# A hybrid decoder block on one core: the order of transpositions, logits and products with v inside an attention slot of the TensorE

**Profile.** One profiled execution on the slowest core, in us unless ns is written; L12 is line 12 of the kernel. 1 busy time (PEld: TensorE's weight loads), 2 busy tenths in 40 slices (PEclk: granted clock), 3 DMA queues, 4 the chain that ended last, 5 costly groups with the idle time before them and its releaser, 6 DMA issues.

```text
span 716.0 us, 9787 instructions
## 1 busy us (share of the span) xinstructions
PE 697.0 (97%) x3402; PEld 560.4 (78%) x3402; DVE 545.4 (76%) x852; ACT 380.6 (53%) x570; POOL 141.8 (20%) x114
## 2 busy tenths in 40 slices
PE   4999999999999999999999999999999999999998
PEld 4776888667666788788888888888888888888886
DVE  4368989988898947667667777876766866997895
ACT  6254655988878765633464343343343343654660
POOL 2000477944564402233410000000000000000000
PEclk9999999999999999999999999999999999999999
DMA  8731314211111141312234588656687547864552
GB/s 245 235 127 60 118 59 117 62 60 59 59 60 60 59 177 61 135 70 60 59 118 140 173 246 249 190 170 200 186 249 237 179 160 298 297 221 140 169 162 88
DMA packets 87554, 104.09 MB, mean 145 GB/s; under 512 B 6871, under 2 KB 65591, under 8 KB 87519
## 3 DMA queue, kind: packets, MB, share of 16 engines
q1 hardware_dynamic: 87375, 103.12, 45.9%
q10 hardware_dynamic: 144, 0.52, 0.2%
HBM read 87.10 MB, written 16.54 MB: 145 GB/s over the span
## 4 chain that ended last, share of the span: by engine, by line
PE 87%; ACT 7%; DVE 4%; issue 2%; DMA 1%; POOL 0%; DVEq 0%; ACTq 0%
PE bank L1767 75%; PE bank L1773 4%; PE bank L1787 2%; ACT tapped L1129 1%; ACT w_hi L934 1%; PE bank L1975 1%; DVE u_acc L622 1%; PE bank L2031 1%; PE bank L1951 1%; DVE xbcT L1427 1%; PE bank L1926 1%; DMA x_in<-in_x 1%; ACT prob L1052 1%; ACT dec L1099 0%; DVE prob L1406 0%
## 5 line engine op out<-in xcount | busy, mean ns | idle before, releaser
L1767 PE MATMUL bank<-h_hi,w_hi 128*128 128x512 f32 (+1 forms) x496 | 192.9, 389 | 0.0
L1767 PE MATMUL bank<-h_lo,w_hi 128*128 128x512 f32 (+1 forms) x496 | 189.9, 383 | 0.0
L1767 PE MATMUL bank<-h_hi,w_lo 128*128 128x512 f32 (+1 forms) x496 | 189.8, 383 | 0.0
L1767 PEld LDWEIGHTS bank<-h_hi,w_hi 128*128 128x128 f32 x496 | 93.2, 188 | 25.7 <-issue 7.8
L1621 DVE SCALAR_TENSOR_TENSOR f<-bank,prm,f 128x511 f32<-128x511 f32 x88 | 65.8, 748 | 60.7 <-ACT f L1182 55.2
L1767 PEld LDWEIGHTS bank<-h_hi,w_lo 128*128 128x128 f32 x496 | 93.2, 188 | 18.4
L1767 PEld LDWEIGHTS bank<-h_lo,w_hi 128*128 128x128 f32 x496 | 93.3, 188 | 17.3
L860 POOL TENSOR_TENSOR u_acc<-tapped,u_acc 128x511 f32<-128x511 f32 (+29 forms) x60 | 90.1, 1502 | 46.1 <-ACT tapped L1129 43.0
L1182 ACT ACTIVATE f<-bank,prm 128x512 f32<-128x512 f32 x44 | 34.2, 777 | 70.4 <-PE bank L1767 70.2
L640 DVE TENSOR_TENSOR w_lo<-w_raw,w_hi 128x2048 fp32r<-128x2048 f32 x24 | 55.6, 2316 | 8.9 <-ACT w_hi L934 8.7
L1767 PE MATMUL bank<-w_hi,g_parts 128*128 128x512 f32 x168 | 53.8, 389 | 0.0
(11 more groups left out here) (279 smaller groups left out, 1228.2 us busy)
## 6 DMA issues: line engine op xcount, KB each, us to landing
w_raw<-in_w_up SPq DMA_DIRECT2D x44, 512.0 KB, 6.1
w_raw<-in_w_in SPq DMA_DIRECT2D x34, 512.0 KB, 4.6
down_raw<-in_w_down SPq DMA_DIRECT2D x22, 512.0 KB, 5.4
weight_sums<-down_raw SPq DMA_DIRECT2D x11, 768.0 KB, 5.3
w_raw<-in_w_out SPq DMA_DIRECT2D x12, 512.0 KB, 4.5
weight_sums<-w_sum SPq DMA_DIRECT2D x11, 512.0 KB, 2.7
w_raw<-weight_sums SPq DMA_DIRECT2D x6, 768.0 KB, 6.0
down_raw<-weight_sums SPq DMA_DIRECT2D x5, 768.0 KB, 4.4
```

Source lines behind the costliest of these rows:

```text
L1767: ins = pe.matmul(o, a, b, start=first and i == 0 and q == 0, stop=last and i == n - 1 and q == 2)
```

**Timings so far.**

- median of 3 runs: 717.45 us (717.26 to 717.74)
- the profiled execution's own time: 717.7 us
- its span in the profile: 716.0 us
- TensorE matmul busy: 697.0 us, 97%
- VectorE busy: 545.4 us, 76%
- ScalarE busy: 380.6 us, 53%
- granted TensorE clock: 1.0 of full speed
- chain that ended last: TensorE 87%, ScalarE 7%, VectorE 4%, issue 2%, DMA 1%

**Computes.**

```python
def block(i):                       # 128 queries; 4 blocks, 8 heads of 64
    score = where(causal, indexer_score, -inf)
    _, idx = lax.top_k(score, topk)          # topk = 128 of 512
    kg, vg = k[idx], v[idx]
    logits = einsum("bqhd,bqkhd->bqhk", qb, kg) * HEAD_DIM ** -0.5
    logits = logits + bias
    logits = where(rel >= 0, logits, -inf)
    p = softmax(logits)
    return einsum("bqhk,bqkhd->bqhd", p, vg)
...
x = x + concatenate([u, att, y]) @ w_out
h = rms_norm(x); f = causal_dwconv(h @ w_up); x = x + (silu(fg) * fa) @ w_down
```

**Change tried.** In every slot from the first attention slot to the first slot of the output projection the steps are sorted by kind: the quarter chunk first, then the transposition, then mask and logits, then the product with v, and all others behind, in the order that they had. The order before was: quarter chunk, product with v, transposition, mask and logits. The number of instructions, their sizes, the bank of each step and the slot of each step stay.

```diff
     put(last, ("norm2", 1), ("sq2", 2, 1), ("h2ev", 0))
+    rank = {k: n for n, k in enumerate(("mg", "turn", "score", "pv"))}
+    for n in range(a0, at[("out", ("att", 0))] + 1):
+        slots[n].sort(key=lambda step: rank.get(step[0], len(rank)))
+
     return [step for parts in zip(front, slots, fill) for part in parts for step in part] + [
```

**Effect.** Run time stayed within half a per cent, up by 0.38%.

The changed kernel took 720.09 us in the median (719.96 to 720.25), the kernel before 717.38 us beside it. The ratio is 1.0038, with a 95% interval of 1.0026 to 1.0049. Its profiled execution took 720.11 us, at a granted clock of 1.0.

What follows compares the result with a forecast made beforehand. The TensorE was taken to bound the stretch; -1.2 switching, -0.4 and +0.45 waits, +1.6 and +0.9 block ends gave about +1.3 us. Forecast 718.7 us, 716.4 to 720.4 in 8 of 10 cases.

Steps and rivals of the forecast that it cites:

- What bounds the stretch: Attention stretch: TensorE bounds it, matmuls without gaps except short waits; only order costs and waits can move the end.
- the output of a block comes late: Block ends 0 and 2: att_hi and att_lo precede the next logits, delaying prob; 1.6 and 0.9 us of wait.
- Behind block 2: End of block 2: logits start about 1.0 us later, prob near 232.1 but wanted near 230.5; about 1.6 us wait.
- Behind block 0: End of block 0: same pattern as at block 2, estimated at 0.9 us of wait.
- The logits come earlier by as much, and prob with them, so that is neutral: Transpositions waiting for prob: losing the product with v as cover, 0.8 to 1.0 us, is mostly offset by earlier logits.
- Near 213 us: TensorE wait of 0.53 us at 212.77: most of it removed, about -0.4 us.
- near 196: Slot at 195.20 of before: its logits had no product with v ahead of them, so 0.45 us is added.
- Switching costs: TensorE, some 13 slots: starting with the transposition gives back 0.06 to 0.15 us per slot, about -1.2 us.
- The strongest case for the other side: ScalarE's idle 1.67 us ahead of the exponential absorbs late block ends; switching gain alone stays, 716.2 us; no chance given.

**Why the prediction was right in direction and short in size.**

It forecast 718.7 us, a loss of 1.3, and the kernel took 720.09 us against 717.38, a loss of 2.7, within the range given but near its end of 720.4. The main cause: the last product with v of a block now ends behind the next logits, so the block's output, which stands ahead of those logits on ScalarE and VectorE, comes late, and prob with it. Between 120 and 275 us the transpositions waited 5.5 us for prob, 1.0 before; with the old order in the two block-end slots alone, 1.9 of the 2.7 us came back. Below, a slot runs from the start of its wide product to the start of the next slot's and is named by the time at which its attention work lies.

**What bounds the stretch.** That the TensorE bounds the stretch, so that only its order and its waits move the end, was right: from 132 to 260 us the stretch grew by 2.77 us, the whole timed difference, with the same instructions.

**The main cause: the output of a block comes late.** It was said that the last product with v of blocks 0 and 2 ends behind the logits, that att_hi and att_lo stand ahead of the next logits on ScalarE and VectorE, and that prob is late by about 1 us when the TensorE wants it. That is what happened. Behind block 2 the exponential moved by 1.13 us, seen from the TensorE's slot, and the slot that waits for its prob grew by 1.70 us (1.6 forecast). Behind block 0 all that follows att_hi on the ScalarE came 0.88 us later; the first unit behind the output was still in time, and the slot that waits for the second unit's prob grew by 1.29 us (0.9 forecast). With the old order put back in these two block-end slots alone the kernel took 718.20 us, 1.9 us less. With the new order in them alone it took 718.82 us, 1.5 us more than the 717.33 of before. The logits waited on engines that do their steps in the order of their list: behind block 2 they were written at 224.46, the VectorE sat idle for att_hi until 225.95, and took them at 226.55, behind att_lo. By the Trainium skill ("PSUM — Partial Sum Buffer", section "Engine vs sequencer instructions") the queues of ScalarE, VectorE and GpSimd "are strict FIFO"; the trace agrees, with 1.5 us in which the engine was idle and written logits lay behind att_lo.

**The lost cover makes it dearer.** In the slot at 231 to 233 us (its place shifts between kernels) four orders of the steps separate the two parts. The slot took 6.05 us before; 7.12 with prob late and the product with v still ahead; 6.64 with prob in time and the transposition first; 7.75 with both. So lateness costs 1.07, lost cover 0.59, and the two nearly add up (1.66 of 1.70). In the slot near 170 they do not: it took 4.97 us before, 5.63 with prob late and the product with v still ahead, 5.11 with prob in time and the transposition first, and 6.26 with both. There 0.66 and 0.14 make 0.80 of the 1.29 us: with prob in time the profile lists no wait at the transposition even without its cover, with prob late the cover was missed. Putting the cover back in the two slots alone returned 0.3 us: the copy to probT is late in the same way, and the product with v then waits 0.64 and 1.00 us for it, and the wait near 187 us grew by 0.6.

**"The logits come earlier by as much, and prob with them, so that is neutral."** This is the step that failed: that prob comes earlier by as much as the cover that is lost. Near 213 us a gain of 0.4 had been forecast, and the slot grew by 0.06, with a wait of 0.62 us. The logits that this slot's prob comes from did end earlier, seen from the TensorE's slots, but the VectorE was not idle for them. Rows of TensorE, VectorE and ScalarE, after (first fence) and before (second fence):

```profile
205.31 0.92 PE L1955 MATMUL bank<-kT,qT 64*128 64x384 f32 x4
204.80 2.37 DVE L626 SCALAR_TENSOR_TENSOR u_acc<-u_in,prm,u_acc 128x504 f32<-128x504 f32 x2
207.10 0.54 DVE L1410 CUSTOM_DVE_ANT_0 prob<-bank,tbias 128x384 f32<-128x384 f32 x1
...
212.93 1.11 ACT L1064 ACTIVATE prob<-prob,stats 128x384 f32<-128x384 f32 x2
```

```profile
205.29 0.92 PE L1951 MATMUL bank<-kT,qT 64*128 64x384 f32 x4
204.41 2.36 DVE L622 SCALAR_TENSOR_TENSOR u_acc<-u_in,prm,u_acc 128x504 f32<-128x504 f32 x2
206.69 0.55 DVE L1406 CUSTOM_DVE_ANT_0 prob<-bank,tbias 128x384 f32<-128x384 f32 x1
...
212.53 1.11 ACT L1060 ACTIVATE prob<-prob,stats 128x384 f32<-128x384 f32 x2
```

The logits ended at 206.23 (205.31 + 0.92), and the VectorE worked on its taps until 207.10; before they ended at 206.21, and the taps until 206.69. From there on the whole chain to prob is 0.40 us later than before, as it had been since the exponential at 172.52 (172.13 before), so the earlier logits moved nothing in it, while the slot that wants prob began 0.82 us later (210.07 against 209.25). Seen from that slot prob came 0.42 us earlier, and the cover lost is 0.81 us (212.77 to 213.58 before). Near 144 us the forecast had no term, and the slot grew by 0.40 with a wait of 0.77 us: there too prob came at the old moment of the slot (3.24 us behind its start, 3.19 before), and the transposition wanted it earlier. Its logits stand in a slot without a product with v, the case that had been priced near 196 alone. Near 196, where the logits stand in a slot without a product with v, 0.45 had been forecast and 0.52 was measured.

**Where earlier logits did pay.** The wait of 1.03 us near 187 fell to 0.42, a gain of 0.61 that was not forecast. It goes with the order in the slot at 170: with the transposition and logits first there, the wait was 0.42 to 0.44 us in three kernels; with the product with v first, 1.03 to 1.04 in three, the output of a block being in its old place on the list in all six. The ScalarE was idle for these logits (0.83 us ahead of the exponential at 172.52), and its steps until 187 follow from there.

**Switching costs.** The sign was right and the size off: -1.2 us over 13 slots was forecast. In the eight slots without a wait it was -0.74 us: 0.10 to 0.15 less in each of the six that hold logits, 0.03 more in each of the two that do not. In the others it cannot be told from the waits. With five slots put back to the old order, which left these gains in four slots with logits and no wait, the kernel took 717.31 us, no different from the 717.33 of before.

**The sum.** Measured by slot: 1.70 + 1.29 + 0.52 + 0.40 + 0.06 - 0.61 - 0.74 = 2.62, and 0.15 in the rest of the stretch. Against its own sum of 1.35 the forecast was short by 0.46 in switching, 0.46 at 213, 0.40 at 144, 0.39 at block 0, 0.10 at block 2, 0.07 at 196 and 0.15 in the rest, and missed the 0.61 at 187 on the other side: 1.42 us in all. So the terms missed by 2.03 us one way and by 0.61 the other, and that the second hid a part of the first was luck. The strongest case for the other side, that the ScalarE's idle time of 1.67 us ahead of the exponential absorbs the late output, did not come about: 0.88 us of it was left, but it was idle for the VectorE and not a reserve.

**What to carry to other kernels.**

Before a step is moved behind another one on the engine that bounds the kernel, list who consumes it on the engines that work in order, and what stands behind that consumer there. Here two products with v that ended their blocks 1.3 and 1.9 us later (from the start of their slot) held up logits that had already been written. A step that looks like mere work ahead of a wait is cover for it, and an earlier input makes up for it only where the next engine was idle for that input; that is read from the idle time and its releaser in that engine's timeline, not from the producer's.

**What the runs showed of the hardware that was not expected.**

A tap of the VectorE (two inputs from SBUF) took 0.73 us in the median of the 49 between 120 and 275 us. In the kernel with a block's output put behind the next logits, one of the five taps behind block 2 took 1.68 us, the last, where a step of GpSimd ran at the same time. Such stretched taps are in the other kernels too: the longest took 1.63 us before and 1.64 in the changed kernel. The line's instructions there (shortest, median and longest in ns), and GpSimd's timeline:

```profile
L630 DVE SCALAR_TENSOR_TENSOR u_acc<-u_in,prm,u_acc x5: 714/734/1679, 228.1 to 231.0; 128x483 f32<-128x483 f32 x1, 128x496 f32<-128x496 f32 x1, 128x495 f32<-128x495 f32 x1, 128x494 f32<-128x494 f32 x1
```

```profile
230.71 1.42 POOL L868 TENSOR_TENSOR u_acc<-tapped,u_acc 128x488 f32<-128x488 f32 x1 [5.75 <-ACT tapped L1137]
```

In the changed kernel that GpSimd step started at 232.01, behind the five taps, and they took 3.54 us in all. That one tap stretched is measured; that GpSimd did it is inferred from the overlap. The Trainium skill ("SBUF — State Buffer", section "Terms") has VectorE and GpSimd share a pair of ports, held for a whole instruction while the loser blocks; the trace is near it: the tap began at 230.97, 0.26 us behind the GpSimd step, and ended 0.52 us behind that step's end, where 0.73 would be the tap's whole work. If the inference is right, a small shift in time can cost the VectorE a microsecond that is in no instruction's own work.
